# Three places for raw expert rows and three gate tables in place of two and four, with the gather's small tables in spare columns

## The chip, the cores and the metric

The kernel runs on one NeuronCore of a Trainium2 chip. The metric is the time of one execution on the device in microseconds (us); lower is better. Engines are named as the profile names them: PE (matrix multiply, PEld its weight loads), DVE (vector), ACT (scalar activations), POOL (GpSimd) and SP (which here only starts transfers). Each engine runs its own instructions in order and waits on semaphores for the others.

## The reference, cut to what matters

The program is one layer of a hybrid decoder (delta net, state space mixer, memory attention, experts) for 1024 prompt and 64 sample tokens. The change lies in the last big part, the experts of `peer_ffn`: for each token, 8 heads choose 16 of 16384 one-neuron experts.

```
idx = jnp.take_along_axis(cand_i, pos, axis=-1)
gate = jax.nn.softmax(best_s, axis=-1).astype(tb.dtype)
act = jax.nn.gelu(jnp.einsum('thkd,td->thk', peer_u[idx], tb), approximate=False)
return jnp.einsum('thk,thkd->td', gate * act, peer_v[idx])
```

## The kernel before, in words

The tokens are split. For 384 of the 1088 tokens the chosen expert rows are **gathered** (one indirect transfer of 128 rows of 8 KB at a time, 384 in all). For the other 704, the **dense** tokens, PE computes all 16384 experts, and a gate table that is zero where an expert was not chosen selects. Both go on side by side in `experts`, so the dense part fills PE while DVE works on the gathered rows.

**The dense loop.** The 16384 experts are 128 rows of 128 experts. A turn takes 4 rows; there are 32 turns. The 704 tokens are two chunks (384 and 320 columns), and `q` counts row and chunk together. For each row and chunk, PE makes the hidden product of `u` (24 matmuls), ACT takes the gelu (`activate`, L2904), DVE multiplies by the gate (`gate`, L2979), ACT rounds to the high part (`hidden_high`, L2912) and DVE subtracts for the low part (`low`, L2985). After the rows come the outputs of the turn: 16 products with `v` of four rows (12 matmuls each), which DVE adds to `residual_dense` (L2994). PE works one row ahead: in turn t it makes rows 1, 2 and 3 of the turn and row 0 of the next, then the outputs. Hidden products use three PSUM banks in turn, outputs three others.

**The weights.** Every row needs its `u` and its `v`, 512 KB each. SP fetches one raw block into `stage` (`fetch`, L2772), ACT copies the high part (`high`, L2898), POOL subtracts for the low part (`low`, L2791, 2.3 to 3.0 us each). `stage` has two places, so block n may be fetched when the low part of block n-2 is done; SP waits for that and everything behind it in SP's queue waits too. The order of blocks in a turn is written out in `ORDER`: v0, v1, u3, v2, then u0 of the next turn (below u0'), v3, then u1 and u2 of the next turn (u1', u2'). High and low parts of `u` have two places: u0' goes where u2 was, so its high part also waits until PE is done with row 2.

**The gates.** `G` holds four tables; table g serves two rows for one chunk and is fetched by ACT's queue (`fetch_gates`, L2887) when DVE is done with table g-4.

**The gathered rows.** POOL starts a gather into one of four slots (L2800) when the slot's last user is done; DVE forms the dot product with the token (L3000), ACT the gelu and the coefficient (L2917, L2919), DVE adds coefficient times row (L3012). Twelve of these lie in each turn at fixed places among the dense work. The slots lie in `space`, the columns of the old residual.

So POOL's order is: low v0, gather, low v1, gather, low u3, low v2, gather, low u0', gather, low v3, and later low u1' and u2' among gathers. ACT's order inside a turn is at L2934 to L2972: gelu of a chunk, then one `high`, then `hidden_high`, then the coefficients of a gather.

PE's turns are three to a hardware loop (`pe.Fori(0, TRIPLES)`), so it jumps back once in three turns.

Of the kernel before, what the change touches and what calls it, by code (L numbers as in the profile page):

```python
# [15 lines left out]
F32 = mybir.dt.float32  # L16
F32R = mybir.dt.float32r
U32 = mybir.dt.uint32
ACT = mybir.ActivationFunctionType
AX = mybir.AxisListType  # L20

D_MODEL, SEQ, SEQS, STEPS = 1024, 1024, 8, 8
SAMPLE = SEQS * STEPS
T = SEQ + SAMPLE
P = 128
# [20 lines left out]
DCHUNKS = [(0, 384), (384, 320)]  # L46
BLOCK = 64
PICKS = PHEADS * TOPK
SLOTS = 4
# [225 lines left out]
def opening(nc, bank, xs, const, names, d, kept, tab, rows):  # L275
# [5 lines left out]

    G = GATED
    STREAM = 4
# [2424 lines left out]
def experts(nc, bank, banks, const, d, gd, fd, xg, idx, gate_of, space, hs, hd, hg):  # L2708
# [2 lines left out]

    GROUP = 4
    CH = len(DCHUNKS)
    M, O = CH * GROUP, CH * KT
    TURNS = NKEYS // GROUP
    TRIPLES = TURNS // 3
# [15 lines left out]
    with Phase(nc) as ctx:  # L2734
        def sb(name, shape, dt=F32):
            return ctx.enter_context(nc.sbuf_tensor(f"exp_{name}", shape, dt))

        def signal(name, per=1, unit=1):
            return Signal(nc, ctx, f"exp_{name}", per, unit)
        slot = space[:, 0:SLOTS * 2 * D_MODEL].rearrange("p (s x n) -> p s x n", s=SLOTS, x=2)  # L2740
        stage = sb("stage", [P, 2, D_MODEL])
        Uh, Ul = sb("u_hi", [P, 2, D_MODEL], F32R), sb("u_lo", [P, 2, D_MODEL], F32R)
        Vh, Vl = sb("v_hi", [P, GROUP, D_MODEL], F32R), sb("v_lo", [P, GROUP, D_MODEL], F32R)
        Ah, Al = sb("hidden_hi", [P, GROUP, DTOK], F32R), sb("hidden_lo", [P, GROUP, DTOK], F32R)
        G = sb("gates", [P, 4, 2 * DCHUNKS[0][1]])
        dots, gelus, coefs = sb("dots", [P, PICKS]), sb("dot_gelus", [P, PICKS]), sb("coefs", [P, PICKS])
        loaded = [signal(f"loaded{r}", 1, 16) for r in range(2)]
        hi_done, lo_done = signal("w_hi_done"), signal("w_lo_done")
        g_loaded = [signal(f"gates_loaded{r}", 1, 16) for r in range(4)]
        h_loaded, last_loaded = signal("residual_loaded", 1, 16), signal("residual_last_loaded", 1, 16)  # L2750
        hidden, gelu, gated = signal("hidden_product"), signal("gelu_ready"), signal("gated")
        ah_ready, al_ready = signal("hidden_hi_ready"), signal("hidden_lo_ready")
# [5 lines left out]
        def gates_of(q):  # L2758

            return q // (2 * CH) * CH + q % CH  # L2760

        with nc.Block() as block:
            @block.sync
            def _(sp):
                def fetch(x, j, turn):
                    n = place(x, j, turn)
                    if n >= 2:
                        sp.wait_ge(lo_done.sem, lo_done.at(n - 1))
                    src = d[f"peer_{x}"][GROUP * turn + j]
                    if x == "u":  # L2770
                        src = src.rearrange("p k n -> p (k n)")
                    sp.dma_start(stage[:, n % 2, :], src).then_inc(loaded[n % 2].sem, 16)  # L2772
                for j in range(FIRST):
                    fetch("u", j, 0)
                for k in range(KT):
                    sp.dma_start(hd[:, k, :], hs[k, :, GTOK:T]).then_inc(h_loaded.sem, 16)
                for turn in range(TURNS):
                    for x, j, ahead in ORDER:
                        if turn + ahead < TURNS:
                            fetch(x, j, turn + ahead)  # L2780
                sp.wait_ge(axpy.sem, axpy.at(R))
                for k in range(KT):
                    sp.dma_start(hg[:, k, :], hs[k, :, 0:GTOK]).then_inc(last_loaded.sem, 16)

            @block.gpsimd
            def _(pool):
                def low(x, j, turn):
                    n = place(x, j, turn)
                    hi, lo = (Vh[:, j, :], Vl[:, j, :]) if x == "v" else (Uh[:, j % 2, :], Ul[:, j % 2, :])
                    pool.wait_ge(hi_done.sem, hi_done.at(n + 1))  # L2790
                    nc.gpsimd.tensor_tensor(lo, stage[:, n % 2, :], hi.bitcast(F32), ALU.subtract).then_inc(lo_done.sem, 1)  # L2791

                def gather(n):

                    if n >= R:
                        return
                    g, r = divmod(n, PICKS)
                    if n >= SLOTS:
                        pool.wait_ge(axpy.sem, axpy.at(n - SLOTS + 1))
                    nc.gpsimd.indirect_dma_start(slot[:, n % SLOTS, :, :].rearrange("p x n -> p (x n)"), None, d["peer_rows"],  # L2800
                                                 bass.IndirectOffsetOnAxis(ap=idx[:, g, r:r + 1], axis=0)).then_inc(gathered[n % SLOTS].sem, 16)
                for n in range(2):
                    gather(n)
                for j in range(FIRST):
                    low("u", j, 0)
                for turn in range(TURNS):
                    last = turn == TURNS - 1
                    n = PER * turn + 2
                    low("v", 0, turn)
                    gather(n)  # L2810
                    low("v", 1, turn)
                    gather(n + 1)
                    low("u", 3, turn)
                    low("v", 2, turn)
                    gather(n + 2)
                    if not last:
                        low("u", 0, turn + 1)
                    gather(n + 3)
                    low("v", 3, turn)
                    gather(n + 4)  # L2820
                    gather(n + 5)
                    for m in range(3):
                        gather(n + 6 + m)
                    if not last:
                        low("u", 1, turn + 1)
                        low("u", 2, turn + 1)
                    for m in range(3):
                        gather(n + 9 + m)

            @block.tensor  # L2830
            def _(pe):
                def count(i, x, per, n):

                    return i * (3 * per) + (x * per + n)
# [12 lines left out]
                def outputs(v_ready, i, x):  # L2847
                    pe.wait_ge(lo_done.sem, v_ready)
                    pe.wait_ge(al_ready.sem, count(i, x, M, M + 3))
                    for k in range(KT):  # L2850
                        s = slice(P * k, P * k + P)
                        for c, (a, n) in enumerate(DCHUNKS):
                            o = CH * k + c
                            out = bank[OB[(O * x + o) % 3]][:, 0:n]
                            pe.wait_ge(added.sem, count(i, x, O, o + 1))
                            for j in range(GROUP):
                                mm = split_product(nc, out, (Vh[:, j, s], Vl[:, j, s]), (Ah[:, j, a:a + n], Al[:, j, a:a + n]),
# [24 lines left out]
            def _(act):  # L2882
                def fetch_gates(g):
                    rows, c = divmod(g, CH)
                    a, n = DCHUNKS[c]
                    if rows < NKEYS // 2:
                        act.dma_start(G[:, g % 4, 0:2 * n], gd[rows, :, a // BLOCK:(a + n) // BLOCK, :].rearrange("i b n -> i (b n)")).then_inc(g_loaded[g % 4].sem, 16)  # L2887

                def high(x, j, turn):
                    n = place(x, j, turn)  # L2890
                    hi = Vh[:, j, :] if x == "v" else Uh[:, j % 2, :]
                    act.wait_ge(loaded[n % 2].sem, loaded[n % 2].at(n // 2 + 1))
                    row = GROUP * turn + j
                    if x == "v" and turn > 0:
                        act.wait_ge(product.sem, product.at(O * turn))
                    if x == "u" and row >= 2:
                        act.wait_ge(hidden.sem, hidden.at(CH * (row - 1)))
                    nc.scalar.activation(hi, stage[:, n % 2, :], ACT.Copy).then_inc(hi_done.sem, 1)  # L2898

                def activate(q):  # L2900
                    n = DCHUNKS[q % CH][1]
# [4 lines left out]
                def hidden_high(q):  # L2906

                    a, n = DCHUNKS[q % CH]
                    act.wait_ge(gated.sem, gated.at(q + 1))
                    if q // CH % 2:  # L2910
                        fetch_gates(gates_of(q) + 4)
                    nc.scalar.activation(Ah[:, q // CH % GROUP, a:a + n], bank[HB[q % 3]][:, 0:n], ACT.Copy).then_inc(ah_ready.sem, 1)  # L2912

                def coefficient(n):
# [10 lines left out]
                def gather_step(e):  # L2925
# [2 lines left out]
                        coefficient(e // 2)  # L2928
                    elif e // 2 - 1 >= 0 and (e // 2) % PICKS == 0:
                        take_acc(e // 2 // PICKS - 1)  # L2930
                for q in range(4):
                    fetch_gates(q)
                high("u", 0, 0)
                high("u", 1, 0)  # L2934
                activate(0)
# [2 lines left out]
                for turn in range(TURNS):  # L2938
# [6 lines left out]
                    for s in range(M):  # L2945
                        q = M * turn + CH + s
# [24 lines left out]
            def _(v):  # L2971
                def gate(q):  # L2972
                    n = DCHUNKS[q % CH][1]
                    v.wait_ge(gelu.sem, gelu.at(q + 1))
                    g = gates_of(q)
                    v.wait_ge(g_loaded[g % 4].sem, g_loaded[g % 4].at(g // 4 + 1))
                    b = bank[HB[q % 3]][:, 0:n].rearrange("p (b n) -> p b n", n=BLOCK)
                    own = G[:, g % 4, 0:2 * n].rearrange("p (b x n) -> p b x n", x=2, n=BLOCK)[:, :, q // CH % 2, :]
                    nc.vector.tensor_tensor(b, b, own, ALU.mult).then_inc(gated.sem, 1)  # L2979

                def low(q):
# [42 lines left out]
                for turn in range(TURNS):  # L3024
# [3 lines left out]
                    for s in range(M):  # L3028
                        q = M * turn + CH + s
# [193 lines left out]
```

## Time and profile before

| | us |
|---|---|
| median of 3 runs | 5043.36 |
| the runs | 5050.16, 5031.41, 5043.36 |
| the profiled execution, its own time | 5048.99 |
| its span, first to last instruction | 5047.2 |
| busy in the span: PE | 4459.3 (88%) |
| DVE | 3165.6 (63%) |
| POOL | 1860.2 (37%) |
| ACT | 1560.4 (31%) |

The experts' stage is the last 2.1 ms of the span, from about 2935 us. Matmuls overlap in the records (a start each 0.15 to 0.18 us, a length of some 0.33 us), so PE's idle time is read from the rows of waits, which give the idle time before an instruction and what ended it.

### The profile page before, as it was taken

How to read it: one execution, taken by the hardware profiler on the slowest of the kernel's cores; microseconds unless marked ns; L12 is line 12 of the kernel's file. 1: busy time of each engine (PE TensorE's matmuls, PEld its weight loads, DVE VectorE, ACT ScalarE, POOL GpSimd, SP SyncE). 2: the span in 40 equal slices, each digit the busy share in tenths (PEclk: the TensorE clock that was granted, in tenths of full speed). 3: DMA queues.
4: the chain of work that ended last, by engine and by line, in shares of the span. 5: the costliest groups of instructions: out<-in, count | busy, mean ns of one | idle time of the engine just before them, and what ended most of it. 6: DMA issues, size and time to landing. Idle time of an engine off the chain costs nothing. (4 is left out here: it accounts for less than half of the span.)

```text
span 5047.2 us, 74579 instructions
## 1 busy us (share of the span) xinstructions
PE 4459.3 (88%) x28093; PEld 4264.0 (84%) x28093; DVE 3165.6 (63%) x6526; ACT 1560.4 (31%) x2997; POOL 1860.2 (37%) x1043
## 2 busy tenths in 40 slices
PE   7899999986886998799857779999999999999996
PEld 4888888886776998499747779999999999999996
DVE  3455555554666332236799957777777777777776
ACT  2333333332332221122226533323333333333332
POOL 0222222211221320131025545555555555555552
PEclk9899999988998999899978889999999999999998
DMA  4111111112322313221005578888788878878885
GB/s 149 53 40 40 40 40 40 40 28 68 81 70 66 149 55 136 93 70 42 15 15 152 159 258 292 289 287 291 280 290 288 292 278 286 291 282 286 284 290 186
DMA packets 296749, 806.48 MB, mean 160 GB/s; under 512 B 26111, under 2 KB 165807, under 8 KB 244399
## 3 DMA queue, kind: packets, MB, share of 16 engines
q1 hardware_dynamic: 222766, 354.19, 22.3%
q0 software_dynamic: 55296, 402.68, 22.0%
q10 hardware_dynamic: 18432, 46.15, 2.6%
q8 instruction: 170, 2.79, 0.2%
q14 instruction: 85, 0.69, 0.0%
HBM read 720.17 MB, written 82.77 MB: 159 GB/s over the span
## 5 line engine op out<-in xcount | busy, mean ns | idle before, releaser
L127 PE MATMUL psum_banks<-f_dense_hi,exp_u_hi 128*128 128x384 f32 (+1 forms) x2048 | 669.8, 327 | 73.5 <-POOL exp_u_lo L2791 55.6
L2800 POOL DMA_INDIRECT residual<-in_peer_rows,pick_index x384 | 498.1, 1297 | 589.0 <-DVE psum_banks L3012 529.9
L127 PE MATMUL psum_banks<-exp_hidden_hi,exp_v_hi 128*128 128x384 f32 (+1 forms) x2048 | 662.4, 323 | 4.3 <-issue 2.8
L129 PE MATMUL psum_banks<-f_dense_hi,exp_u_lo 128*128 128x384 f32 (+1 forms) x2048 | 665.9, 325 | 0.0
L128 PE MATMUL psum_banks<-f_dense_lo,exp_u_hi 128*128 128x384 f32 (+1 forms) x2048 | 665.2, 325 | 0.0
L129 PE MATMUL psum_banks<-exp_hidden_hi,exp_v_lo 128*128 128x384 f32 (+1 forms) x2048 | 662.5, 324 | 0.0
L3000 DVE CUSTOM_DVE_ANT_0 residual<-residual,f_rows 128x1024 f32<-128x1024 f32 x384 | 620.9, 1617 | 64.5 <-DMA residual<-in_peer_rows,pick_index 63.7
L128 PE MATMUL psum_banks<-exp_hidden_lo,exp_v_hi 128*128 128x384 f32 (+1 forms) x2048 | 661.2, 323 | 0.0
L3012 DVE SCALAR_TENSOR_TENSOR psum_banks<-residual,exp_coefs,psum_banks 128x1024 f32<-128x1024 f32 x381 | 487.7, 1280 | 0.0
L127 PEld LDWEIGHTS psum_banks<-f_dense_hi,exp_u_hi 128*128 128x128 f32 x2048 | 389.2, 190 | 83.9 <-issue 36.9
L2791 POOL TENSOR_TENSOR exp_v_lo<-exp_stage,exp_v_hi 128x1024 fp32r<-128x1024 f32 x128 | 323.4, 2527 | 262.6 <-ACT exp_v_hi L2898 262.0
L2917 ACT ACTIVATE exp_dot_gelus<-exp_dots 128x1 f32<-128x1 f32 x384 | 77.9, 203 | 1027.1 <-DVE exp_dots L3000 1027.1
L127 PEld LDWEIGHTS psum_banks<-exp_hidden_hi,exp_v_hi 128*128 128x128 f32 x2048 | 385.0, 188 | 8.2 <-DVE residual_dense L2994 4.8
L128 PEld LDWEIGHTS psum_banks<-f_dense_lo,exp_u_hi 128*128 128x128 f32 x2048 | 389.0, 190 | 0.0
L129 PEld LDWEIGHTS psum_banks<-f_dense_hi,exp_u_lo 128*128 128x128 f32 x2048 | 388.8, 190 | 0.0
L129 PEld LDWEIGHTS psum_banks<-exp_hidden_hi,exp_v_lo 128*128 128x128 f32 x2048 | 385.1, 188 | 0.0
L128 PEld LDWEIGHTS psum_banks<-exp_hidden_lo,exp_v_hi 128*128 128x128 f32 x2048 | 384.8, 188 | 0.0
L2791 POOL TENSOR_TENSOR exp_u_lo<-exp_stage,exp_u_hi 128x1024 fp32r<-128x1024 f32 x128 | 310.7, 2434 | 83.1 <-ACT exp_u_hi L2898 81.8
L2994 DVE TENSOR_TENSOR residual_dense<-residual_dense,psum_banks 128x384 f32<-128x384 f32 (+1 forms) x512 | 261.3, 517 | 103.8 <-PE psum_banks L129 101.5
L2979 DVE TENSOR_TENSOR psum_banks<-psum_banks,exp_gates 128x384 f32<-128x384 f32 (+1 forms) x256 | 135.8, 530 | 302.3 <-ACT psum_banks L2904 299.6
L127 PE MATMUL psum_banks<-x_normed_hi,dn_w_hi 128*128 128x384 f32 (+1 forms) x768 | 281.9, 367 | 23.1 <-POOL dn_w_lo L152 23.1
L152 POOL TENSOR_TENSOR dn_w_lo<-dn_w,dn_w_hi 128x1024 fp32r<-128x1024 f32 x32 | 90.2, 2820 | 533.5 <-ACT dn_w_hi L149 533.5
(482 smaller groups left out, 10026.4 us busy)
## 6 DMA issues: line engine op xcount, KB each, us to landing
exp_stage<-in_peer_u SPq DMA_DIRECT2D x128, 512.0 KB, 5.6
exp_stage<-in_peer_v SPq DMA_DIRECT2D x128, 512.0 KB, 4.2
expert_gates<-route_gates SPq DMA_DIRECT2D x11, 4096.0 KB, 15.9
exp_gates<-expert_gates ACTq DMA_DIRECT2D x64, 384.0 KB, 4.7
exp_gates<-expert_gates ACTq DMA_DIRECT2D x64, 320.0 KB, 6.8
dn_w<-in_w_dn SPq DMA_DIRECT2D x32, 512.0 KB, 3.7
ssd_w<-in_w_ssm SPq DMA_DIRECT2D x20, 512.0 KB, 4.8
ssd_row_decay<-gate_rows SPq DMA_DIRECT2D x16, 576.0 KB, 13.8
```

The source lines that it names most:

```text
L127: nc.tensor.matmul(out, w[0], x[0], start=start, stop=False)
L128: nc.tensor.matmul(out, w[0], x[1], start=False, stop=False)
L129: return nc.tensor.matmul(out, w[1], x[0], start=False, stop=stop)
L152: return self.nc.gpsimd.tensor_tensor(self.lo[:, place, :, :], self.raw[:, :, :], self.hi[:, place, :, :].bitcast(F32), ALU.subtract)
L2791: nc.gpsimd.tensor_tensor(lo, stage[:, n % 2, :], hi.bitcast(F32), ALU.subtract).then_inc(lo_done.sem, 1)
L2800: nc.gpsimd.indirect_dma_start(slot[:, n % SLOTS, :, :].rearrange("p x n -> p (x n)"), None, d["peer_rows"], bass.IndirectOffsetOnAxis(ap= ...
L2917: nc.scalar.activation(gelus[:, r:r + 1], dots[:, r:r + 1], ACT.Gelu).then_inc(dot_gelu.sem, 1)
L2979: nc.vector.tensor_tensor(b, b, own, ALU.mult).then_inc(gated.sem, 1)
L2994: nc.vector.tensor_tensor(hd[:, k, a:a + n], hd[:, k, a:a + n], bank[OB[(O * turn + o) % 3]][:, 0:n], ALU.add).then_inc(added.sem, 1)
L3000: nc.vector.tensor_tensor_reduce(u, u, xg[:, g, :], 1.0, 0.0, ALU.mult, ALU.add, dots[:, r:r + 1]).then_inc(dotted.sem, 1)
L3012: op = nc.vector.scalar_tensor_tensor(acc, rows, coefs[:, r:r + 1], acc, ALU.mult, ALU.add)
```

## The change

Three sizes in `experts` change. `stage` gets three places: block n may be fetched when the low part of block n-3 is done. `G` gets three tables: table g is fetched when DVE is done with table g-3; since the two chunks alternate, a place now holds tables of either chunk. The three tables `dots`, `gelus` and `coefs` (384 columns together) lose their own buffers and lie in `space` behind the four slots, so the profile will name them `residual`. Per partition that is 4096 bytes more for `stage`, 3072 less for `G` and 1536 less for the small tables. No instruction of arithmetic is added or removed.

```diff
-    GROUP = 4
+    GROUP, STAGES, TABLES = 4, 3, 3
...
-        stage = sb("stage", [P, 2, D_MODEL])
+        stage = sb("stage", [P, STAGES, D_MODEL])
...
-        G = sb("gates", [P, 4, 2 * DCHUNKS[0][1]])
-        dots, gelus, coefs = sb("dots", [P, PICKS]), sb("dot_gelus", [P, PICKS]), sb("coefs", [P, PICKS])
-        loaded = [signal(f"loaded{r}", 1, 16) for r in range(2)]
+        G = sb("gates", [P, TABLES, 2 * DCHUNKS[0][1]])
+        ends = SLOTS * 2 * D_MODEL
+        dots, gelus, coefs = (space[:, ends + PICKS * n:ends + PICKS * n + PICKS] for n in range(3))
+        loaded = [signal(f"loaded{r}", 1, 16) for r in range(STAGES)]
...
                     n = place(x, j, turn)
-                    if n >= 2:
-                        sp.wait_ge(lo_done.sem, lo_done.at(n - 1))
+                    if n >= STAGES:
+                        sp.wait_ge(lo_done.sem, lo_done.at(n - STAGES + 1))
...
                     if q // CH % 2:
-                        fetch_gates(gates_of(q) + 4)
+                        fetch_gates(gates_of(q) + TABLES)
...
-                for q in range(4):
-                    fetch_gates(q)
+                for g in range(TABLES):
+                    fetch_gates(g)
```

The order of instructions on the engines stays, but for two places. SP's queue at the start of `experts`, before (the semaphore's name in brackets is that of an earlier phase that used the same number; here it is `w_lo_done`):

```order
L2772 DMA exp_stage<-in_peer_u 128x1024 x2
L2772 DMA exp_stage<-in_peer_u 128x1024 [waits open_x_loaded1]
L2776 DMA residual_dense<-residual_kept 128x704 x8
L2772 DMA exp_stage<-in_peer_v 128x1024 [waits open_x_loaded1] x2
L2772 DMA exp_stage<-in_peer_u 128x1024 [waits open_x_loaded1]
L2772 DMA exp_stage<-in_peer_v 128x1024 [waits open_x_loaded1]
```

and of the change at the same place:

```order
L2773 DMA exp_stage<-in_peer_u 128x1024 x3
L2777 DMA residual_dense<-residual_kept 128x704 x8
L2773 DMA exp_stage<-in_peer_v 128x1024 [waits open_x_loaded2] x2
L2773 DMA exp_stage<-in_peer_u 128x1024 [waits open_x_loaded2]
L2773 DMA exp_stage<-in_peer_v 128x1024 [waits open_x_loaded2]
```

The third fetch, and the eight of `residual_dense` behind it, no longer wait; all later fetches stand in the same order with a wait on an earlier count. The gate tables on ACT's queue at the start of `experts`, before:

```order
L2887 DMA exp_gates<-expert_gates 128x768
L2887 DMA exp_gates<-expert_gates 128x640
L2887 DMA exp_gates<-expert_gates 128x768
L2887 DMA exp_gates<-expert_gates 128x640
L2898 ACTIVATE exp_u_hi<-exp_stage 128x1024 [waits open_consts_loaded]
```

and of the change:

```order
L2888 DMA exp_gates<-expert_gates 128x768
L2888 DMA exp_gates<-expert_gates 128x640
L2888 DMA exp_gates<-expert_gates 128x768
L2899 ACTIVATE exp_u_hi<-exp_stage 128x1024 [waits open_consts_loaded]
L2899 ACTIVATE exp_u_hi<-exp_stage 128x1024 [waits open_small_loaded]
```

The fourth table goes out of the first burst and is fetched one place later in ACT's program, and so each table after it.

## Rows read from the trace of the kernel before

**Rows 1.** The experts' matmuls as one stretch: start:end, us, busy time by engine, PEclk, DMA share, GB/s.
```profile
2942.94:4996.00 2053.06, 2001.25 (x12284) 1987.13 (x12284) 1543.12 (x2174) 650.44 (x1538) 1127.81 (x637) 0.99 0.81 285
```
**Rows 2.** Who waited for whom from 2930 us on: total us, times, longest.
```profile
DVE residual_dense L2994 <- PE psum_banks L129: 101.5, 105, 1.6
ACT exp_v_hi L2898 <- DMA exp_stage<-in_peer_v: 75.8, 39, 5.0
DVE residual L3000 <- DMA residual<-in_peer_rows,pick_index: 63.7, 86, 3.1
PE psum_banks L127 <- POOL exp_u_lo L2791: 55.6, 27, 26.0
PE psum_banks L127 <- DVE exp_hidden_lo L2985: 17.6, 9, 3.5
```
**Rows 3.** PE's timeline: start, length, instruction, idle time before it and what ended it.
```profile
2942.94 0.69 PE L127 MATMUL psum_banks<-f_dense_hi,exp_u_hi 128*128 128x384 f32 x1 [25.95 <-POOL exp_u_lo L2791]
2971.82 0.69 PE L127 MATMUL psum_banks<-f_dense_hi,exp_u_hi 128*128 128x384 f32 x1 [3.37 <-POOL exp_u_lo L2791]
...
3532.20 0.43 PE L127 MATMUL psum_banks<-f_dense_hi,exp_u_hi 128*128 128x384 f32 x1 [1.61 <-DVE exp_hidden_lo L2985]
...
3619.76 0.44 PE L127 MATMUL psum_banks<-f_dense_hi,exp_u_hi 128*128 128x384 f32 x1 [1.46 <-POOL exp_u_lo L2791]
...
3726.37 0.44 PE L127 MATMUL psum_banks<-f_dense_hi,exp_u_hi 128*128 128x384 f32 x1 [1.30 <-DVE exp_hidden_lo L2985]
```
**Rows 4.** POOL's timeline in one turn.
```profile
3597.55 2.39 POOL L2791 TENSOR_TENSOR exp_v_lo<-exp_stage,exp_v_hi 128x1024 fp32r<-128x1024 f32 x1 [4.97 <-ACT exp_v_hi L2898]
...
3601.07 2.81 POOL L2791 TENSOR_TENSOR exp_v_lo<-exp_stage,exp_v_hi 128x1024 fp32r<-128x1024 f32 x1
...
3617.26 2.38 POOL L2791 TENSOR_TENSOR exp_u_lo<-exp_stage,exp_u_hi 128x1024 fp32r<-128x1024 f32 x1 [1.12 <-ACT exp_u_hi L2898]
```
**Rows 5.** ACT's timeline in the same turn (ACTq starts a transfer).
```profile
3603.67 1.06 ACT L2898 ACTIVATE exp_u_hi<-exp_stage 128x1024 fp32r<-128x1024 f32 x1 [0.30 <-DMA exp_stage<-in_peer_u]
...
3607.13 0.47 ACT L2904 ACTIVATE psum_banks<-psum_banks 128x384 f32<-128x384 f32 x1 [1.54 <-PE psum_banks L129]
3610.69 1.06 ACT L2898 ACTIVATE exp_v_hi<-exp_stage 128x1024 fp32r<-128x1024 f32 x1 [3.09 <-DMA exp_stage<-in_peer_v]
...
3616.14 1.04 ACT L2898 ACTIVATE exp_u_hi<-exp_stage 128x1024 fp32r<-128x1024 f32 x1
...
3618.82 0.33 ACTq L2887 DMA_DIRECT2D exp_gates<-expert_gates  x1
```
**Rows 6.** SP's queue in the same turn: start of each transfer.
```profile
3599.97 0.33 SPq L2772 DMA_DIRECT2D exp_stage<-in_peer_u  x1
3603.91 0.33 SPq L2772 DMA_DIRECT2D exp_stage<-in_peer_v  x1
3608.30 0.33 SPq L2772 DMA_DIRECT2D exp_stage<-in_peer_u  x1
```
**Rows 7.** DVE's timeline in the same turn.
```profile
3612.64 2.67 DVE L3000 CUSTOM_DVE_ANT_0 residual<-residual,f_rows 128x1024 f32<-128x1024 f32 x1
...
3630.23 0.50 DVE L2979 TENSOR_TENSOR psum_banks<-psum_banks,exp_gates 128x320 f32<-128x320 f32 x1 [0.92 <-ACT psum_banks L2904]
```
**Rows 8.** The gate tables' transfers, all of them, from issue to landing.
```profile
DMA to landing us min/median/max: 3.0/6.0/14.4
```
**Rows 9.** Short stretches by engine, columns as in rows 1.
```profile
3684.49:3687.90 3.41, 3.07 (x10) 3.08 (x11) 3.41 (x6) 1.11 (x4) 3.24 (x3) 0.50 0.96 350
4452.49:4455.90 3.41, 3.41 (x13) 3.41 (x12) 3.41 (x4) 0.97 (x3) 3.23 (x3) 0.50 1.06 349
```
**Rows 10.** Turn 0: ACT's and POOL's timelines.
```profile
2959.53 1.06 ACT L2898 ACTIVATE exp_v_hi<-exp_stage 128x1024 fp32r<-128x1024 f32 x1 [4.56 <-DMA exp_stage<-in_peer_v]
...
2969.34 2.36 POOL L2791 TENSOR_TENSOR exp_u_lo<-exp_stage,exp_u_hi 128x1024 fp32r<-128x1024 f32 x1
```

More of the change, by code:

```diff
@@ L2744, in experts @@
         Ah, Al = sb("hidden_hi", [P, GROUP, DTOK], F32R), sb("hidden_lo", [P, GROUP, DTOK], F32R)
-        G = sb("gates", [P, 4, 2 * DCHUNKS[0][1]])
-        dots, gelus, coefs = sb("dots", [P, PICKS]), sb("dot_gelus", [P, PICKS]), sb("coefs", [P, PICKS])
-        loaded = [signal(f"loaded{r}", 1, 16) for r in range(2)]
+        G = sb("gates", [P, TABLES, 2 * DCHUNKS[0][1]])
+        ends = SLOTS * 2 * D_MODEL
+        dots, gelus, coefs = (space[:, ends + PICKS * n:ends + PICKS * n + PICKS] for n in range(3))
+        loaded = [signal(f"loaded{r}", 1, 16) for r in range(STAGES)]
         hi_done, lo_done = signal("w_hi_done"), signal("w_lo_done")
-        g_loaded = [signal(f"gates_loaded{r}", 1, 16) for r in range(4)]
+        g_loaded = [signal(f"gates_loaded{r}", 1, 16) for r in range(TABLES)]
         h_loaded, last_loaded = signal("residual_loaded", 1, 16), signal("residual_last_loaded", 1, 16)
@@ L2771, in fetch @@
                         src = src.rearrange("p k n -> p (k n)")
-                    sp.dma_start(stage[:, n % 2, :], src).then_inc(loaded[n % 2].sem, 16)
+                    sp.dma_start(stage[:, n % STAGES, :], src).then_inc(loaded[n % STAGES].sem, 16)
                 for j in range(FIRST):
@@ L2790, in low @@
                     pool.wait_ge(hi_done.sem, hi_done.at(n + 1))
-                    nc.gpsimd.tensor_tensor(lo, stage[:, n % 2, :], hi.bitcast(F32), ALU.subtract).then_inc(lo_done.sem, 1)
+                    nc.gpsimd.tensor_tensor(lo, stage[:, n % STAGES, :], hi.bitcast(F32), ALU.subtract).then_inc(lo_done.sem, 1)
                 def gather(n):
@@ L2886, in fetch_gates @@
                     if rows < NKEYS // 2:
-                        act.dma_start(G[:, g % 4, 0:2 * n], gd[rows, :, a // BLOCK:(a + n) // BLOCK, :].rearrange("i b n -> i (b n)")).then_inc(g_loaded[g % 4].sem, 16)
+                        act.dma_start(G[:, g % TABLES, 0:2 * n], gd[rows, :, a // BLOCK:(a + n) // BLOCK, :].rearrange("i b n -> i (b n)")).then_inc(g_loaded[g % TABLES].sem, 16)
                 def high(x, j, turn):
@@ L2891, in high @@
                     hi = Vh[:, j, :] if x == "v" else Uh[:, j % 2, :]
-                    act.wait_ge(loaded[n % 2].sem, loaded[n % 2].at(n // 2 + 1))
+                    act.wait_ge(loaded[n % STAGES].sem, loaded[n % STAGES].at(n // STAGES + 1))
                     row = GROUP * turn + j
@@ L2897, in high @@
                         act.wait_ge(hidden.sem, hidden.at(CH * (row - 1)))
-                    nc.scalar.activation(hi, stage[:, n % 2, :], ACT.Copy).then_inc(hi_done.sem, 1)
+                    nc.scalar.activation(hi, stage[:, n % STAGES, :], ACT.Copy).then_inc(hi_done.sem, 1)
                 def activate(q):
@@ L2975, in gate @@
                     g = gates_of(q)
-                    v.wait_ge(g_loaded[g % 4].sem, g_loaded[g % 4].at(g // 4 + 1))
+                    v.wait_ge(g_loaded[g % TABLES].sem, g_loaded[g % TABLES].at(g // TABLES + 1))
                     b = bank[HB[q % 3]][:, 0:n].rearrange("p (b n) -> p b n", n=BLOCK)
-                    own = G[:, g % 4, 0:2 * n].rearrange("p (b x n) -> p b x n", x=2, n=BLOCK)[:, :, q // CH % 2, :]
+                    own = G[:, g % TABLES, 0:2 * n].rearrange("p (b x n) -> p b x n", x=2, n=BLOCK)[:, :, q // CH % 2, :]
                     nc.vector.tensor_tensor(b, b, own, ALU.mult).then_inc(gated.sem, 1)
```

## The prediction

> **What bounds the kernel now.** I read first the stretch that holds the experts' matmuls [rows 1]: 2053 of the 5047 us, with PE busy for 2001.25 us and the granted clock at 0.99. No other engine is near that: DVE 1543, POOL 1128, ACT 650. So PE is the bound of this stage, nothing in the change makes its 12284 matmuls shorter, and a gain can only come from the some 52 us in which PE stands still, and from half clock behind such stops. Before 2935 us the change does nothing.
>
> The view of waits tells who stops PE [rows 2]: the low part of a `u` block from POOL, 27 times, 55.6 us, and a row that names DVE, 9 times, 17.6 us. PE's timeline [rows 3] parts the first sum: 25.95 us are the one wait at the start of the stage, before the first `u` is there; 3.37 us lie in turn 0; the other 25 waits make 55.6 - 25.95 - 3.37 = 26.3 us, about one of 1 us in each turn, always before the fourth hidden row, the u0' of the next turn. The question is what makes u0' late.
>
> I followed one of them back, the 1.46 us at 3619.76. The low part of u0' runs on POOL from 3617.26 to 3619.64 and POOL had stood idle for ACT's high part [rows 4]; that ran at 3616.14, at once when ACT was free [rows 5]. ACT was late because of an earlier stop: at 3610.69 it had waited 3.09 us for the transfer of v2. From there a chain goes on without a gap: the rounding of the hidden chunk, DVE's low part, a dot product of 2.67 us [rows 7], the coefficient for which ACT waits, the gelu, the high part of u0'. SP had started v2 at 3603.91 [rows 6], just when the low part of v1 ended (3601.07 + 2.81 = 3603.88, [rows 4]): the place in `stage` came free there and not before. It landed some 6.8 us later, but ACT wanted it at 3607.60, when its gelu ended [rows 5]. So two places are one too few here, and the 75.8 us that ACT waits for `v` blocks [rows 2] come mostly from this block. PE's wait is 1.46 us of the 3.09: without the wait for v2 the low part of u0' would have been there up to 3.09 - 1.46 = 1.6 us before PE asks.
>
> **The change, part by part.**
>
> Three places. v2 may now be fetched when the low part of v0 is done, at 3597.55 + 2.39 = 3599.94 [rows 4], 4.0 us earlier. That is the moment at which u3 started before; u3 itself moves forward into the outputs of the turn before, since it then waits only for u2'. u3 had landed at 3603.67, 3.7 us after its issue [rows 5, 6]. So v2's landing is bounded by 3.7 us (u3 at the same moment, beside the same gather) and 6.8 us (its own before): at 3603.7 to 3606.8, both before ACT's 3607.60. I take the first. u0' moves into v2's old moment, 3603.91 in place of 3608.30: with 6.8 us it lands at 3610.7, and ACT, whose chain is then some 3 us earlier, asks for it at about 3613. Every wait of this kind goes if the landing is earlier by the 3 us that it was late; with 4 us given, I take all 26.3 us as gone, and bound it by 0 from the other side (if another link of the chain is as late).
>
> What is late next: the chain keeps its other links, among them the dot of 2.67 us, and the slack of at most 1.6 us. PE would then stop only at the jumps back of its loop.
>
> Turn 0. PE's 3.37 us come from POOL, where low v0, a gather, low v1, a gather and low u3 run in a row to 2969.34 + 2.36 = 2971.7. The head of it is ACT's high part of v0, which waited 4.56 us for a transfer [rows 10] behind the eight blocks of `residual_dense`. These go out earlier now, but with more in front of the engines, which are full; only one gate table (320 KB) less is in the way, at 350 GB/s [rows 9] some 0.9 us. I take 1 us, bounds 0 and 3.4.
>
> Clock. After the longest two of the waits the records show half clock: 10 matmuls in 3.07 us and 13 in 3.41 us [rows 9], against 0.163 us each in the whole stretch (2001.25 / 12284). That is 1.4 + 1.3 = 2.7 us which go with their waits; bounds 0 and 2.7.
>
> Three gate tables. The tightest table is then the second chunk of row u0': it is issued when the first chunk of row 3 has been gated, at 3618.82 [rows 5], and used at 3630.23 [rows 7], 11.4 us later. Before, the place had a longer lead. All tables landed in 3.0 to 14.4 us, median 6.0 [rows 8]; the 14.4 belongs to the burst at the start. Behind a late table stand, on DVE, an accumulation and the first adds of the outputs, and PE asks for the first of them only three output chunks later (three banks), some 3 us after its usual time. So it costs nothing until a landing takes over 14 us; cost 0, bounds 0 and 0.4 us a turn (14.4 - 14).
>
> The small tables in `space`: the same instructions on other addresses of the same memory. Operations of 0.2 and 0.3 us do not change; 0, as no row of this trace shows a price for an address either way. The first wait of 25.95 us stays: u0 and u1 are issued and ordered as before.
>
> The jumps. The nine waits that name DVE's low part come three turns apart (3726.37 - 3532.20 = 194 us, [rows 3]), and the count that PE needs there was reached in the turn before. By this they belong to the loop's jump and stay: 0. The Trainium skill says the same of such a place (Runtime: NRT & Kernel Launch, Instruction fetch mechanics): a taken branch out of the fetched pages makes the engine wait for the target's instructions. By the row's own name the sum would have up to 17.6 us more; that is a rival below.
>
> Sum: 26.3 + 1 + 2.7 = 30.0 us less. Against the profiled execution's 5048.99 us that gives 5019; that execution lies 5.6 us above the median of the three runs, in which I see no reason of this stage's, so over the median: 5043.36 - 30 = 5013 us, 0.6% less.
>
> **The rivals.**
>
> *Half of it* (another link is late). For it: the slack is only 1.6 us, and a block more stands in the queues earlier, beside gathers that take part in the same dots; DVE already waits 63.7 us for them [rows 2]. Against: the 2.67 us dot found its rows there. If 13 us of the 26.3 stay: 5043 - 13 = 5030.
>
> *Nothing*: PE's waits are made by POOL's order whatever lands when. Against it is the idle time of POOL before u0' [rows 4], which ends with ACT. 5043.
>
> *Slower: the moved fetch takes from the gathers.* u3 now comes in the outputs, where DVE's adds feed PE and the dots between them wait for gathers. At 285 GB/s [rows 1] its 512 KB are 1.8 us a turn, 57 us over 31 turns, on top of 63.7. PE feels it once DVE is later than three banks hide, some 3 us; if all reached PE: 5013 + 57 = 5070. Against: DVE waited 101.5 us for PE's outputs [rows 2], so it is ahead there, and the transfer leaves the hidden rows by as much as it enters the outputs. The Trainium skill has a rule that speaks for this one (DMA: Bandwidth & Descriptors, Issuing engines are not separate DMA queues): transfers started by SP, ACT and GpSimd run on the same 16 engines and interleave, so a fetch that starts earlier brings no bandwidth. The trace agrees as far as it goes: a share of 0.81 and 285 GB/s with all three queues at work, and 0.96 at 350 GB/s in a short stretch [rows 1, 9].
>
> *More*: the nine waits shrink as well, as the name of the row would have it: 5013 - 17.6 = 4995.
>
> **How the numbers follow.** A measurement of this kernel can tell about 0.5% (25 us) from no change. All waits gone (5006 to 5020): 0.60. Half: 0.27. Nothing: 0.04. Slower: 0.05. More: 0.04. The predicted time is the first case's 5013. The range goes up to the middle case with its own spread and down past the first: 4998 to 5036, which leaves out the last three cases and their 0.13; the first case alone would have 5003 to 5023. The border of faster by 0.5% is 5018, close to the forecast, and the three runs before differ by 19 us: of the first case I count 0.49 as faster, of the second 0.03, with all of the last: 0.56. Slower by over 0.5%: 0.04. The rest, 0.40, is within 0.5%.
>
> **What would show it.** Right: PE's waits for the low part of `u` from 27 to a few, with 26 and 2 to 3 us left at the start; ACT's waits for `v` blocks from 75.8 to under 10 us; v2's fetch at the end of low v0 in each turn; nine waits at the jumps as before; DVE's gate never ended by a gate table. Wrong: u0' still late though ACT no longer waits for v2 (then the chain of dot and coefficient is the limit); DVE's waits for gathers well over 64 us and PE waiting for `residual_dense`; a gate waiting for its transfer.

## The result, and the profile after

| | before | after |
|---|---|---|
| median of 4 runs, us | 5043.9 (5031.4 to 5050.2) | 4986.9 (4979.3 to 4990.7) |
| ratio of after to before | | 0.9888 (95%: 0.9866 to 0.9911) |
| span of the profiled execution | 5047.2 | 4983.4 |
| start of the experts' matmuls | 2942.94 | 2933.26 |
| their stretch | 2053.95 | 1999.62 |

The change made the kernel 57 us faster, 1.1%. I had forecast 30 us and a range of 4998 to 5036: the direction was right, the size about half, and the time lies 11 us under the range. Of the 64 us between the two profiled spans, 54.3 lie in the experts' stretch; the other 9.7 are its earlier start, in which the change has no part (in the runs below the stretch starts anywhere from 2924.6 to 2942.9 us, with old and new fetches alike).

The stretch of the kernel after, columns as in [rows 1], and every piece of it at half clock (1.2 in place of 2.4 GHz):

```profile
2933.26:4932.88 1999.62, 1981.91 (x12288) 1978.69 (x12288) 1491.55 (x2174) 655.32 (x1538) 1105.66 (x637) 1.00 0.82 293
2933.26:2937.66 4.40, 4.40 (x14) 4.40 (x15) 0.00 (x0) 1.95 (x2) 2.36 (x1) 0.50 1.04 426
2961.60:2965.01 3.41, 3.41 (x12) 3.41 (x12) 2.02 (x2) 0.29 (x2) 3.25 (x2) 0.51 0.99 395
3135.60:3139.01 3.41, 3.41 (x12) 3.41 (x12) 0.00 (x0) 0.00 (x0) 2.41 (x2) 0.50 0.30 55
```

These three pieces are 11.2 us. Before there were 35.0 us in eight: 4.3 at the start, two of 6.8, five of 3.4. The stretch of before to its last matmul ([rows 1] end four matmuls short) and two of the pieces, both behind a jump of the loop:

```profile
2942.94:4996.89 2053.95, 2002.14 (x12288) 1987.76 (x12288) 1544.01 (x2174) 650.44 (x1538) 1127.81 (x637) 0.99 0.81 285
3339.70:3346.52 6.82, 5.73 (x18) 5.73 (x19) 0.36 (x1) 0.00 (x0) 3.04 (x2) 0.50 0.67 249
4107.70:4111.11 3.41, 3.41 (x12) 3.41 (x11) 0.00 (x0) 0.00 (x0) 1.35 (x2) 0.51 0.54 204
```

The waits of the kernel after from 2900 us on (columns as in [rows 2]):

```profile
DVE residual_dense L2995 <- PE psum_banks L129: 162.1, 183, 1.6
DVE residual L3001 <- DMA residual<-in_peer_rows,pick_index: 51.3, 71, 2.0
PE psum_banks L127 <- POOL exp_u_lo L2792: 28.6, 2, 25.8
ACT exp_u_hi L2899 <- DMA exp_stage<-in_peer_u: 23.3, 2, 21.2
PE psum_banks L127 <- DVE exp_hidden_lo L2986: 9.2, 6, 2.2
ACT exp_v_hi L2899 <- DMA exp_stage<-in_peer_v: 6.4, 6, 3.7
PE psum_banks L127 <- issue: 5.7, 4, 2.6
```

Against [rows 2], PE's 27 waits for the low part of `u` are two, the 25.8 us at the start and 2.75 us in turn 0. ACT's waits for `v` fell from 75.8 to 6.4 us, and for `u` nothing is left but two at the start. DVE's waits for gathers fell a little, to 51.3, so the earlier fetches took nothing from them. The rows "DVE exp_hidden_lo" and "issue" together are nine stops at the jumps (187 us apart, 12.3 us in all, 17.6 before) and one of 2.63 us in the last turn, where no row is made ahead.

One turn of the kernel after, from the timeline of all engines, beside [rows 4 to 6]:

```profile
3573.24 2.40 POOL L2792 TENSOR_TENSOR exp_v_lo<-exp_stage,exp_v_hi 128x1024 fp32r<-128x1024 f32 x1 [4.50 <-ACT exp_v_hi L2899]
3575.67 0.33 SPq L2773 DMA_DIRECT2D exp_stage<-in_peer_v  x1
3580.08 0.33 SPq L2773 DMA_DIRECT2D exp_stage<-in_peer_u  x1
3583.67 1.05 ACT L2899 ACTIVATE exp_v_hi<-exp_stage 128x1024 fp32r<-128x1024 f32 x1
3589.12 1.04 ACT L2899 ACTIVATE exp_u_hi<-exp_stage 128x1024 fp32r<-128x1024 f32 x1
3590.25 2.41 POOL L2792 TENSOR_TENSOR exp_u_lo<-exp_stage,exp_u_hi 128x1024 fp32r<-128x1024 f32 x1 [1.13 <-ACT exp_u_hi L2899]
```

v2 is issued when the low part of v0 ends (3573.24 + 2.40 = 3575.64) and lands 3.7 us later, at 3579.4; ACT comes for it at 3583.67 and waits for nothing. So v2 has 4.3 us to spare, where before it was 3.09 us late. It is both issued 4 us earlier and landed in 3.7 us in place of 6.8, as the prediction had it.

### The profile page after: what moved, and what is told of

Same layout as the page of the kernel before. It is cut to its first block and busy times, and to the rows that moved or that the text cites. A ratio compares the mean times of both kernels' runs of the same rounds, so it can differ in the third digit from the quotient of the medians.

```text
span 4983.4 us, 74579 instructions
## 1 busy us (share of the span) xinstructions
PE 4431.1 (89%) x28093; PEld 4245.0 (85%) x28093; DVE 3115.3 (63%) x6526; ACT 1565.5 (31%) x2997; POOL 1839.0 (37%) x1043
## 5 line engine op out<-in xcount | busy, mean ns | idle before, releaser
L2801 POOL DMA_INDIRECT residual<-in_peer_rows,pick_index x384 | 470.5, 1225 | 670.3 <-DVE psum_banks L3013 607.7
L3001 DVE CUSTOM_DVE_ANT_0 residual<-residual,f_rows 128x1024 f32<-128x1024 f32 x384 | 556.3, 1449 | 51.9 <-DMA residual<-in_peer_rows,pick_index 51.3
L3013 DVE SCALAR_TENSOR_TENSOR psum_banks<-residual,psum_banks 128x1024 f32<-128x1024 f32 x381 | 488.0, 1281 | 0.0
L2918 ACT ACTIVATE residual<-residual 128x1 f32<-128x1 f32 x384 | 77.9, 203 | 1030.8 <-DVE residual L3001 1030.7
```

Source lines behind the costliest of these rows:

```text
L2918: nc.scalar.activation(gelus[:, r:r + 1], dots[:, r:r + 1], ACT.Gelu).then_inc(dot_gelu.sem, 1)
L3001: nc.vector.tensor_tensor_reduce(u, u, xg[:, g, :], 1.0, 0.0, ALU.mult, ALU.add, dots[:, r:r + 1]).then_inc(dotted.sem, 1)
L3013: op = nc.vector.scalar_tensor_tensor(acc, rows, coefs[:, r:r + 1], acc, ALU.mult, ALU.add)
```

## The experiments

The kernel before ran beside each group of kernels: its medians there were 5034.7 (e1 to e4), 5040.3 (e5 to e8) and 5044.4 us (e9, e10), and a ratio below is to the one beside it. These medians differ by 10 us, so kernels of different groups, and the change itself (0.9888), are best compared by their ratios. "u0' stops" are PE's waits for the low part of u0', so the row of PE's waits for POOL less two of them: the start and the one before row 3 of turn 0. A block's landing is read from SP's queue, block by block.

**e1: v2's fetch alone late.**

```diff
-                        sp.wait_ge(lo_done.sem, lo_done.at(n - STAGES + 1))
+                        sp.wait_ge(lo_done.sem, lo_done.at(n - 1 if (x, j) == ("v", 2) else n - STAGES + 1))
```

> The changed kernel, but the fetch of v2 alone waits for one block more (the low part of v1), as before the change; three places and all else stay. Theory A (the gain is v2's landing: it came 3 us after ACT asked for it, and the low part of u0' followed): ACT waits for v blocks again, 60 to 80 us, PE stops for the low part of u some 25 times with 24 to 32 us of idle time, the experts' stretch goes from 2000 back to 2040 to 2055 us, the time to 5030 to 5045. By A each stop also costs some 0.27 us beyond its recorded idle time and sometimes half clock, so the stretch grows by clearly more than the idle time does. Theory B (the gain is that transfers and POOL's subtractions are spread better, with shorter dots on DVE and fuller DMA queues): the seven other blocks are still early, so it stays within 12 us of 4987.

Measured: 5005.0 us, ratio 0.9944 (0.9920 to 0.9969). That is 28 us over the change by the ratios and 18 by the medians: a third to a half of the gain is lost, not all of it. Theory A in this form missed, and so did Theory B. v2 was issued at its old moment, but landed in 4.7 us in the median, where the kernel before had 5.8; ACT waited for it in every turn, yet only four waits, 36.0 - 25.8 - 2.8 = 7.4 us, reached PE beside those of the start and of turn 0:

```profile
ACT exp_v_hi L2899 <- DMA exp_stage<-in_peer_v: 47.4, 34, 4.2
PE psum_banks L127 <- POOL exp_u_lo L2792: 36.0, 6, 25.8
```

**e2: v2's fetch alone early.** All others wait as with two places.

```diff
-                    if n >= STAGES:
-                        sp.wait_ge(lo_done.sem, lo_done.at(n - STAGES + 1))
+                    if n >= 2:
+                        sp.wait_ge(lo_done.sem, lo_done.at(n - 2 if (x, j) == ("v", 2) else n - 1))
```

> Three places, but every fetch waits as with two, except that v2 may go one block earlier (after the low part of v0). Theory A: ACT's waits for v blocks fall below 15 us. The next late block is u0', which starts at its old moment and lands some 1 to 1.5 us after ACT asks, against 1.1 us of slack: PE still stops for the low part of u, but under 0.6 us at a time and below 12 us in all; time 4990 to 5010. Theory B: only one block in eight is moved, so most of the gain is lost: 5025 or more.

Measured: 4995.4 us, ratio 0.9911 (0.9884 to 0.9938), one u0' stop, of 0.2 us. Theory A held.

```profile
PE psum_banks L127 <- POOL exp_u_lo L2792: 28.7, 3, 26.0
```

One fetch of eight, moved by one block, brings most of the gain: some 45 of 56 us by the ratios.

**e3: two places, but three gate tables, and the small tables in `space`.**

```diff
-    GROUP, STAGES, TABLES = 4, 3, 3
+    GROUP, STAGES, TABLES = 4, 2, 3
```

> The changed kernel with two places as before; three gate tables and the small tables behind the slots stay. Theory A: nothing of the gain is theirs and they cost nothing: 5036 to 5052, PE's waits for the low part of u 50 to 60 us in some 27 stops, none that ends with a gate table. Rival: other addresses or one table less bring part of the gain: under 5030. Second rival: three tables are late with the old chain: over 5055.

Measured: 5037.8 us, ratio 1.0003 (0.9984 to 1.0021).

```profile
PE psum_banks L127 <- POOL exp_u_lo L2792: 58.6, 27, 25.9
```

The two other parts of the change together cost and bring nothing that could be told from noise, as predicted; they were not tried one by one.

**e4: the changed kernel with PE's loop written out.**

```diff
-                with pe.Fori(0, TRIPLES) as i:
-                    for x in range(3):
-                        body(i, x, False)
-                for turn in range(3 * TRIPLES, TURNS):
-                    body(TRIPLES, turn - 3 * TRIPLES, turn == TURNS - 1)
+                for turn in range(TURNS):
+                    body(0, turn, turn == TURNS - 1)
```

> The changed kernel with PE's loop over three turns written out, 32 turns one after the other, so there is no jump back; every wait is on the same counts. Theory J (the nine stops that the profile puts down to DVE's low part are the loop's jump): they vanish; with 12.3 us of idle time, 9 x 0.27 us of refill and one stretch of half clock of 3.4 us (1.7 us lost), 16 us less: 4971. Theory N (the name in the row is right, DVE's low part is late there): the stops stay, 4987.

Measured: 4965.8 us, ratio 0.9861 (0.9827 to 0.9895). All nine stops went; PE's waits from 2900 us on are:

```profile
PE psum_banks L127 <- POOL exp_u_lo L2792: 28.7, 2, 25.8
PE psum_banks L127 <- issue: 2.6, 1, 2.6
```

So the stops belonged to the jump, though the rows name DVE: nothing in DVE's work was changed. The Trainium skill (Runtime: NRT & Kernel Launch, Instruction fetch mechanics) says that a taken branch out of the fetched pages waits for its target's instructions; this run agrees as far as it goes, with 12.3 us of idle time in nine jumps that are gone without them. No row shows that PE waited there for instructions. By the ratios the jumps were worth 14 us (0.9888 to 0.9861, with intervals that overlap; the stretch is 14.5 us shorter), by the medians 21.

**e5: u3 and v2 late.**

```diff
-                        sp.wait_ge(lo_done.sem, lo_done.at(n - STAGES + 1))
+                        sp.wait_ge(lo_done.sem, lo_done.at(n - 1 if (x, j) in (("u", 3), ("v", 2)) else n - STAGES + 1))
```

> Three places and three tables; the fetches of u3 and of v2 both wait one block more, as with two places, and all other fetches stay early. With v2 alone late the time was 5005 us, a third of the loss. Theory A (v2 is late for two reasons of about one size, its late issue and u3's transfer beside it): now most of the loss is back, 5020 to 5040 us, over 20 waits of PE for the low part of u, and v2 lands some 6 to 7 us after its issue in place of 4.7. Rival B (u3 does not matter, the issue of v2 alone does): 4998 to 5012 us as with v2 alone late, some 5 such waits, v2 landing in 4.7 us.

Measured: 5026.7 us, ratio 0.9971 (0.9959 to 0.9984); 22 u0' stops, one of them in turn 0; v2 lands in 6.0 us in the median.

```profile
PE psum_banks L127 <- POOL exp_u_lo L2792: 56.3, 24, 26.1
```

Theory A in its second form holds: v2's late issue, and u3's transfer just ahead of it, which makes it land later. Some three quarters of the gain are gone; the rest stays with the six fetches that are still early.

**e6: two places and the loop written out** (the edits of e3 and e4 together).

> Two places, three tables, and PE's loop written out, so without jumps: the two kinds of stop are parted from the other side. Theory A (stops for u0' and stops at jumps are independent and add up): the 4966 us of three places written out, plus 27 us of idle time in some 25 waits, plus 25 x 0.27 = 7 us of refilling, plus some 4 us of half clock: 5004 us, 4995 to 5012. Rival C (the jumps make u0' late, or their half clock does): 4970 to 4990. Rival D (without the rests at jumps u0' is the later, so each stop grows): 5015 to 5035.

Measured: 5112.8 us, ratio 1.0137 (1.0121 to 1.0153). All three theories missed; Rival D had the sign, not the size. The nine jumps are gone and the kernel is slower than with them (e3), by 67 us by the ratios and 75 by the medians:

```profile
ACT exp_v_hi L2896 <- DMA exp_stage<-in_peer_v: 154.0, 33, 7.2
PE psum_banks L127 <- POOL exp_u_lo L2792: 106.4, 33, 25.7
```

The stops for u0' come in every turn and are of up to 3.1 us, with 124 us at half clock in the stretch. What sets their length is read from v2's transfer. Two of them, as PE's timeline has them:

```profile
3229.99 0.44 PE L127 MATMUL psum_banks<-f_dense_hi,exp_u_hi 128*128 128x384 f32 x1 [3.03 <-POOL exp_u_lo L2792]
4031.61 0.45 PE L127 MATMUL psum_banks<-f_dense_hi,exp_u_hi 128*128 128x384 f32 x1 [1.18 <-POOL exp_u_lo L2792]
```

and the v2 of the same two turns (KB, us from issue to landing):

```profile
exp_stage<-in_peer_v SPq DMA_DIRECT2D x1, 512.0 KB, 8.4
exp_stage<-in_peer_v SPq DMA_DIRECT2D x1, 512.0 KB, 6.5
```

Landing less stop is 5.4 and 5.3 us. In the kernel before it is the same: 6.8 less the 1.46 us of [rows 3] is 5.3. Over all stops of before, e3, e5, e6 and e7 the median of this difference is 5.3 to 5.6, and in e5 it lies between 5.25 and 5.34 for all 21 behind turn 0. **So PE stops when v2, issued at the end of low v1, lands later than 5.3 us after its issue, for as long as it is late.** (In e6, where v2 takes over 8.5 us, the stop stays at 3.1 us in all turns but one, and in eight turns PE has a further, mostly short stop some 7 us earlier.)

Not every stop is of this kind. In five turns of before that follow a jump, v2 lands within 4.7 us and it is u0' itself that ACT waits for, 0.6 to 1.7 us; PE's stops there are 0.1 to 0.9 us, 2.8 of the 26.3 us. The longest, from ACT's and PE's timelines:

```profile
3552.73 1.06 ACT L2898 ACTIVATE exp_u_hi<-exp_stage 128x1024 fp32r<-128x1024 f32 x1 [1.70 <-DMA exp_stage<-in_peer_u]
3556.39 0.43 PE L127 MATMUL psum_banks<-f_dense_hi,exp_u_hi 128*128 128x384 f32 x1 [0.84 <-POOL exp_u_lo L2791]
```

In two more turns of before, ACT had waited for u3 too (1.79 and 2.15 us), and PE's stop is over 1 us longer than v2's lateness.

How late it lands depends on the turn's place behind the jump. In the kernel before, with its loop, three turns in a row, with v2 issued at 3220.87, at 3283.00 and, behind the jump that ends at 3340.8, at 3352.38:

```profile
exp_stage<-in_peer_v SPq DMA_DIRECT2D x1, 512.0 KB, 5.5
exp_stage<-in_peer_v SPq DMA_DIRECT2D x1, 512.0 KB, 6.2
exp_stage<-in_peer_v SPq DMA_DIRECT2D x1, 512.0 KB, 4.3
```

Over the nine triples behind a jump the medians are 4.3 us in the turn with the jump, 5.9 in the next, 6.5 in the third; without jumps (e6) 8.7. The two kinds of stop are thus not independent: each rest at a jump lets v2 be in time once.

**e7: a third place that no fetch uses early.**

```diff
-                    if n >= STAGES:
-                        sp.wait_ge(lo_done.sem, lo_done.at(n - STAGES + 1))
+                    if n >= 2:
+                        sp.wait_ge(lo_done.sem, lo_done.at(n - 1))
```

> Three places and three tables, but every fetch still waits for the low part two blocks back, as with two places: only the addresses of the blocks change. Theory A (all of the gain comes from fetches that start earlier): as before, 5030 to 5050 us, about 25 waits of PE for the low part of u0'. Rival B (a part comes from the third place itself, for instance because a transfer no longer writes the block next to the one that is read): below 5020 us with waits of other lengths than before.

Measured: 5038.4 us, ratio 0.9995 (0.9978 to 1.0012).

```profile
PE psum_banks L127 <- POOL exp_u_lo L2792: 59.8, 24, 25.7
```

The place alone is worth nothing that could be told from noise; the gain comes with the moment of the fetch.

**e8: e4, with the loads of `residual_dense` behind the first two `v`.**

```diff
-                for k in range(KT):
-                    sp.dma_start(hd[:, k, :], hs[k, :, GTOK:T]).then_inc(h_loaded.sem, 16)
                 for turn in range(TURNS):
                     for x, j, ahead in ORDER:
                         if turn + ahead < TURNS:
                             fetch(x, j, turn + ahead)
+                        if turn == 0 and (x, j) == ("v", 1):
+                            for k in range(KT):
+                                sp.dma_start(hd[:, k, :], hs[k, :, GTOK:T]).then_inc(h_loaded.sem, 16)
```

> PE's loop written out, and the eight loads of residual_dense moved in SP's queue from ahead of v0 of turn 0 to behind v1 of turn 0. Theory A (PE's one stop of 2.75 us in turn 0 comes from v0, which lands late behind those loads): the stop goes with its half clock (3.4 us at half speed, 1.7 us lost) and its refill: 4966 - 4.7 = 4961 us, 4957 to 4964. Rival E (the stop comes from POOL's order in turn 0, low v0, gather, low v1, gather, low u3, whatever lands when): 4964 to 4968, the stop still there. Rival F (residual_dense is then late for the first outputs): a wait of DVE for it, over 4968.

Measured: 4964.5 us, ratio 0.9846 (0.9832 to 0.9859), the fastest of all; against e4's 4965.8 the intervals overlap, so as a time it is unclear, and it lies just over Theory A's range. But the stop in turn 0 is gone, as Theory A says:

```profile
PE psum_banks L127 <- POOL exp_u_lo L2793: 25.9, 1, 25.9
```

and the stretch is 1979.6 us, 5.5 shorter than e4's.

**e9: two places, short gate tables** (from the tenth table on a fetch brings only its first 128 columns; the gates are then not the reference's).

```diff
-                    a, n = DCHUNKS[c]
+                    a, n = DCHUNKS[c][0], DCHUNKS[c][1] if g < 3 * TABLES else BLOCK
```

> Two places and three tables, looped, with every fetch at the old time; but from the tenth gate table on only the first 128 columns of each are fetched (64 KB in place of 384 or 320 KB), so the two tables that are on their way beside v2 weigh 128 KB in place of 704. The gates are then not the reference's; no instruction is added or removed. With whole tables: 5038 us, v2 landing in 6.1 us in the median, a stop of PE for u0' of the landing less 5.3 us. Theory A (the tables beside v2 make it late; the 576 KB are some 1.6 us at 350 GB/s): v2 lands in 4.5 us, nearly all stops for u0' go though no fetch starts earlier, 4990 to 5010 us. Rival G (the two gathers of 1 MB beside it make it late, the tables hardly count): v2 in over 5.5 us, 15 or more such stops, 5020 to 5040 us.

Measured: 5005.2 us, ratio 0.9924 (0.9896 to 0.9952). v2 lands in 4.7 us in the median, at its old issue; the u0' stops that are left come, but for two, from turns in which it took over 5.3 us:

```profile
PE psum_banks L127 <- POOL exp_u_lo L2792: 36.9, 12, 26.1
```

Theory A held. v2 was late because u3 was just ahead of it (e5) and gate tables from ACT's queue were beside it (e9). The Trainium skill has a rule for it (DMA: Bandwidth & Descriptors, Issuing engines are not separate DMA queues): transfers of SP, ACT and GpSimd interleave on the same engines. The trace agrees: 576 KB less on another queue beside v2 brought it 1.4 us (6.1 in e3, 4.7 here), though all tables were cut and not those two alone. What the gathers on both sides add was not tried.

**e10: e6, with v2's fetch alone early** (the edits of e2 and e4 together).

> As e6 (fetches as with two places, loop written out: 5113 us), but v2 alone is fetched one block earlier; this uses the third place. Theory A (all that e6 lost hangs on v2's landing, which without the rests at the jumps came ever later): v2 lands in time, no stop for u0' after turn 0, and the time is that of three places written out or little more: 4964 to 4978 us, some 140 us under e6. Rival H (a program without jumps and with the old fetches loses by something else too, such as u0' or u3 late): over 4990 us.

Measured: 4975.9 us, ratio 0.9854 (0.9821 to 0.9887), 143 us under e6 by the ratios and level with e4 (0.9861).

```profile
PE psum_banks L127 <- POOL exp_u_lo L2792: 28.8, 2, 25.9
PE psum_banks L127 <- DVE residual_dense L2992: 4.8, 8, 1.3
```

So what e6 lost hung on this one block. What is left beside the start and turn 0 are eight short waits for DVE's adds.

## Why the prediction was off by half

**What a stop costs.** The rows of waits give the time from the end of the last matmul to the start of the next. That is not all that a stop takes. PE's timeline of before around the stop of 1.46 us in [rows 3]:

```profile
3617.85 0.31 PE L128 MATMUL psum_banks<-f_dense_lo,exp_u_hi 128*128 128x320 f32 x1
3617.99 0.31 PE L129 MATMUL psum_banks<-f_dense_hi,exp_u_lo 128*128 128x320 f32 x1
...
3620.05 0.34 PE L128 MATMUL psum_banks<-f_dense_lo,exp_u_hi 128*128 128x384 f32 x1
3620.22 0.34 PE L129 MATMUL psum_banks<-f_dense_hi,exp_u_lo 128*128 128x384 f32 x1
```

A matmul starts 0.14 to 0.15 us after the one before, so without a stop the next would have started at 3618.14; it started at 3619.76, 1.62 us later. The step behind it is 0.29 us in place of 0.17, 0.12 more. Together 1.74 us, 0.28 more than the row's 1.46: the overlap of two matmuls is lost at each stop. Half clock is the second part: a piece of 3.41 us holds 12 matmuls, which at the stretch's 0.163 us each (2001.25 / 12284, [rows 1]) take 1.96, so 1.45 of 3.41 us are lost, 0.42 of the time at half clock.

With these two prices, and nothing else, the stretch is left with nearly the same time, 1972.6 to 1976.5 us, in all twelve kernels:

| | stretch | PE idle in it | stops | at half clock | left |
|---|---|---|---|---|---|
| before | 2053.95 | 51.7 | 42 | 35.0 | 1975.8 |
| after | 1999.62 | 17.7 | 11 | 11.2 | 1974.1 |
| e1 | 2026.3 | 32.3 | 16 | 35.2 | 1974.8 |
| e2 | 2016.7 | 27.4 | 15 | 24.7 | 1974.8 |
| e3 | 2069.9 | 63.9 | 41 | 52.1 | 1972.6 |
| e4 | 1985.1 | 5.5 | 2 | 11.2 | 1974.3 |
| e5 | 2046.5 | 51.9 | 40 | 21.2 | 1974.5 |
| e6 | 2135.2 | 97.2 | 41 | 124.0 | 1974.4 |
| e7 | 2053.9 | 53.9 | 36 | 31.9 | 1976.5 |
| e8 | 1979.6 | 2.8 | 2 | 4.4 | 1974.4 |
| e9 | 2022.8 | 31.5 | 23 | 21.3 | 1975.9 |
| e10 | 1992.1 | 10.3 | 10 | 11.2 | 1974.3 |

(Idle time and stops count every gap of PE over 0.1 us behind the first matmul of the stretch; "left" is the stretch less idle time, 0.28 us a stop and 0.42 of the time at half clock. Fitted to these twelve rows instead, the two prices are 0.30 us a stop and 0.41 of the time at half clock.) Nothing else in the stretch moved by more than 4 us: the change took stops away, and no matmul became faster.

All the signs that the prediction named for being right came: two waits for the low part of `u`, 6.4 us of ACT's waits for `v`, v2's fetch at the end of low v0, nine stops at the jumps, no gate that waited for its table. The mechanism held; the prices did not.

**The prediction's steps, one by one.**

- *26.3 us of waits for u0'*: right. The row fell by 27.0 us, which are these, 0.6 of turn 0 and 0.1 of the start; that size belongs to the one profile, as said below. In 2.8 of it v2 had been in time and u0' itself late (above, at e6); u0' was moved forward too. Else the way was as described: v2 in place at 3579.4, no wait of ACT, the low part of u0' in time. The chain of dot and coefficient was no second limit.
- *The sum counted a stop at its row's idle time.* This is the step that failed. It left out the 0.28 us at each of 31 stops, 8.7 us, and took half clock as 2.7 us where (35.0 - 11.2) x 0.42 = 10.0 went. The two pieces that it counted were sized rightly (6.8 x 0.42 = 2.9 us); 1.4 more belong to turn 0, and 5.7 to pieces behind jumps and in the last turn, which it had at nothing. Those come and go from profile to profile: three pieces stand behind jumps in before, one in e7, none in e5.
- *"PE would then stop only at the jumps", "stay: 0"*: the place was right (e4), the size not quite: their idle time was 5.3 us less. I don't put this down to the change. e7, with the fetches of before and its time, has 12.4 us in its nine jumps, after 12.3, before 17.6; and e7 against after still makes 54.2 us in the stretch. But in the pair of profiles compared here these 5.3 us, and the half clock behind three of the longer jumps, are part of the 54.3.
- *Turn 0, 1 us*: 0.6. Its cause was right: with the loads of `residual_dense` behind v0 and v1 the stop went (e8).
- *Gate tables and small tables, 0*: right (e3). No gate waited for its table.
- *The start, 25.95 us, stays*: 25.8.

The terms now: idle time 51.7 - 17.7 = 34.0 (27 for `u`, 5.3 at jumps, 1.4 for `residual_dense`, 0.2 in the last turn), refilling 8.7, half clock 10.0. That is 52.7 of 54.3 us. With e7's trace in the place of before's, jumps equal, it is 36.2 + 7.0 + 8.7 = 51.9, near the 54 us between their ratios (52 between their medians). There the waits for u0' are 31.4 us, not 26.3, and the last turn's stop is 3.5 us longer than after's: a profile of one execution sizes such a term to some 5 us, and the last turn was a term that the sum did not have.

**The rivals.** "Half of it", "nothing" and "slower" fell; DVE's waits for gathers went down. "More" came nearest with its 4995, for another reason than it gave: the nine waits hang on the loop, not on DVE.

**What the first experiment corrected.** That v2's issue was the whole matter was my reading after the result, and e1 broke it: u3's earlier transfer is the other part (e5). Fetched a block earlier, u3 no longer stands ahead of v2, and v2 at its old moment lands in 4.7 us, under the 5.3 at which PE begins to wait.

**Open.** Why v2 lands later from turn to turn until a jump's rest (4.3, 5.9, 6.5, and 8.7 without any) was not tried. Transfers that pile up while PE rests nowhere would fit, but e6 rests for 3 us a turn and recovers nothing.

## What to carry to other kernels

Price a stop of the bounding engine as its idle time, plus the overlap that it loses, plus the half clock behind it, and count the stops; here the move of v2 alone (e2) took away a row of 26 us of idle time and some 45 us of the kernel's. Before a buffer is added, look for the one transfer whose lateness the stops follow, and compare its landing with the moment at which it begins to matter: one fetch of eight, or a lighter neighbour on another queue, did most of the work. And a loop's jump can hide another wait: taken away without the cause of the other, it made this kernel slower by some 67 us, and with it faster by some 14 (both by the ratios).

## What the runs showed of the hardware

A jump of PE's loop of three turns cost 0.8 to 4.0 us of idle time, a different length each time, and the trace names DVE or nothing ("issue") for it. PE's last turn, without a row ahead, stopped for 2.6 us with v2 in time and for 5.7 to 9.6 us in all kernels without, except before (2.84). The same 512 KB transfer, started at the same point of the program (v2 at the end of low v1), landed in 3.7 to 10.9 us behind turn 0, by what else was on its way (e5, e9) and by the turn's place behind a jump.
